# Activation sums dealt out between additions, and two of four weight-quarter sums on VectorE

**Trace summary.** One profiled execution on the slowest core, in us unless ns is written; L12 is line 12 of the kernel. 1 busy time (PEld: TensorE's weight loads), 2 busy tenths in 40 slices (PEclk: granted clock), 3 DMA queues, 4 the chain that ended last, 5 costly groups with the idle time before them and its releaser, 6 DMA issues.

```text
span 1602.3 us, 24059 instructions
## 1 busy us (share of the span) xinstructions
PE 1570.5 (98%) x9272; PEld 1406.5 (88%) x9272; DVE 895.6 (56%) x1364; ACT 604.9 (38%) x1009; POOL 912.5 (57%) x1103
## 2 busy tenths in 40 slices
PE   9999999999799999999999999999999999999998
PEld 5889988988799999999998888878889878888887
DVE  5696357257655656647556746049965753232234
ACT  4422466334242342442542511248853412222222
POOL 2543565336768778768762656354415865555562
PEclk9999999999899999999999999999999999999999
DMA  9473212212042232333352222110003332322221
GB/s 362 184 290 130 92 41 100 84 49 92 27 141 80 83 118 79 119 112 125 105 175 89 84 79 102 66 43 1 2 9 128 130 128 93 105 92 103 80 93 53
DMA packets 50348, 163.15 MB, mean 102 GB/s; under 512 B 6336, under 2 KB 8768, under 8 KB 46656
## 3 DMA queue, kind: packets, MB, share of 16 engines
q1 hardware_dynamic: 50240, 161.68, 28.9%
HBM read 158.78 MB, written 2.10 MB: 100 GB/s over the span
## 4 chain that ended last, share of the span: by engine, by line
PE 88%; DVE 6%; issue 2%; POOL 1%; ACT 1%; DMA 1%; SPq 0%; POOLq 0%; DVEq 0%
PE ps L2103 25%; PE ps L2104 24%; PE ps L2105 24%; PE ps L2742 3%; PE ps L2704 2%; PE ps L2731 1%; PE ps L2609 1%; PE ps L2597 1%; PE ps L2637 1%; DVE mod_acc L1439 1%; PE ps L2421 1%; POOL w_lo L744 1%; DMA mod_big<-w_mod_dram 1%; PE ps L2632 1%; DVE tmp_b L1670 1%
## 5 line engine op out<-in xcount | busy, mean ns | idle before, releaser
L744 POOL TENSOR_TENSOR w_lo<-raw,w_hi 128x256 fp32r<-128x256 f32 x776 | 644.9, 863 | 490.6 <-ACT w_hi L949 359.3
L2103 PE MATMUL ps<-h,w_hi 128*128 128x512 f32 (+2 forms) x1016 | 356.6, 351 | 2.5 <-DVE h L1562 1.3
L2104 PE MATMUL ps<-h,w_lo 128*128 128x512 f32 (+2 forms) x1016 | 354.2, 349 | 0.0
L2105 PE MATMUL ps<-h,w_hi 128*128 128x512 f32 (+2 forms) x1016 | 353.9, 348 | 0.0
L2103 PEld LDWEIGHTS ps<-h,w_hi 128*128 128x128 f32 x1016 | 191.4, 188 | 27.1 <-issue 3.4
L2105 PEld LDWEIGHTS ps<-h,w_hi 128*128 128x128 f32 x1016 | 191.3, 188 | 16.9
L2104 PEld LDWEIGHTS ps<-h,w_lo 128*128 128x128 f32 x1016 | 191.4, 188 | 16.5
L1660 DVE SCALAR_TENSOR_TENSOR xl<-ps,mods,xl 128x384 f32<-128x384 f32 (+2 forms) x144 | 73.0, 539 | 217.6 <-PE ps L2105 216.4
L949 ACT ACTIVATE w_hi<-raw 128x1024 fp32r<-128x1024 f32 x120 | 126.5, 1054 | 113.7 <-PE ps L2105 107.7
L2103 PE MATMUL ps<-hidl,w_hi 128*128 128x384 f32 (+2 forms) x448 | 151.2, 337 | 12.0 <-DVE xc L1660 9.5
L2104 PE MATMUL ps<-hidh,w_lo 128*128 128x384 f32 (+2 forms) x448 | 150.4, 336 | 0.0
(11 more groups left out here) (301 smaller groups left out, 3172.0 us busy)
## 6 DMA issues: line engine op xcount, KB each, us to landing
raw<-units_dram SPq DMA_DIRECT2D x187, 512.0 KB, 3.3
mod_ring<-w_mod_dram SPq DMA_DIRECT2D x96, 256.0 KB, 3.8
mod_big<-w_mod_dram SPq DMA_DIRECT2D x16, 1024.0 KB, 10.1
mod_late<-w_mod_dram SPq DMA_DIRECT2D x8, 1024.0 KB, 7.8
xl<-x_dram SPq DMA_DIRECT2D x2, 2048.0 KB, 8.1
bias<-bias_dram SPq DMA_DIRECT2D x8, 384.0 KB, 3.7
xc<-ctx_dram SPq DMA_DIRECT2D x2, 1024.0 KB, 10.1
out_dram<-out_t SPq DMA_DIRECT2D x16, 128.0 KB, 1.8
```

What stands on the lines that cost most here:

```text
L744: ins = nc.gpsimd.tensor_tensor(w_lo[:, s, sl], src[:, sl], w_hi[:, s, sl].bitcast(F32), op=ALU.subtract)
L2103: mm(out, a[0], b[1], start=start, stop=False, skip_group_check=onto)
L2104: mm(out, a[1], b[0], start=False, stop=False, skip_group_check=onto)
L2105: return mm(out, a[0], b[0], start=False, stop=stop, skip_group_check=onto)
```

**Old kernel.**

| | before |
|---|---|
| median of 3 runs | 1605.53 us (1604.51 to 1607.28) |
| profiled execution, time | 1604.1 us |
| profiled execution, span | 1602.3 us |
| PE (TensorE) busy | 1570.5 us, 98% |
| DVE (VectorE) busy | 895.6 us, 56% |
| ACT (ScalarE) busy | 604.9 us, 38% |
| POOL (GpSimd) busy | 912.5 us, 57% |
| mean granted TensorE clock | 0.995 |

**Reference program.**

```python
def squared_relu_mlp(h, w_in, w_out):
    return jnp.square(jax.nn.relu(h @ w_in)) @ w_out
...
        xl = xl + ml[2] * yl
        xl = xl + ml[5] * squared_relu_mlp(modulate(xl, norm_mlp_g[i], ml[3], ml[4]), w_mlp_in[i], w_mlp_out[i])
        if not last:
            xc = xc + mc[2] * yc
            xc = xc + mc[5] * squared_relu_mlp(modulate(xc, norm_mlp_g[i], mc[3], mc[4]), w_mlp_in[i], w_mlp_out[i])
```

**Change tried.** In block 0, VectorE's activation sums are cut into their single steps (`differ`, `join`, `less`) and placed between the additions of the output tiles. GpSimd's first weight sum of block 1 waits for one low part of the activation sums in place of two. In blocks 2 to 6 the first two weight sums (`outer_sums`) are made by VectorE, ahead of the addition of the last tile of the block before; GpSimd keeps them in block 1, and block 7 had them on VectorE already.

```diff
--- before.py
+++ after.py
@@ -783,7 +783,7 @@
                         raw_here(1)
                         raw_here(3)
                         if b == 1:
-                            pool.wait_ge(t_lo, 2)
+                            pool.wait_ge(t_lo, 1)
                         else:
                             pool.wait_ge(lo_made, M0 + block_first(b - 1) + 4)
                         summed(w_sum, a21, a22, ALU.add)
@@ -791,7 +791,7 @@
                         pool.wait_ge(w_sums, n + 1)
                         summed(a21, a11, a21, ALU.subtract)
 
-                    if b < 7:
+                    if b == 1:
                         outer_sums()
                     low(w, 4)
                     pool.wait_ge(w_sums, n + 2)
@@ -1683,16 +1683,17 @@
                 def half_f(j, i, tok):
                     return (h_lo if i else h_hi)[:, 4 * j:4 * j + 4, tok].bitcast(F32)
 
-                def difference(dst, spare, j0, tok0, j1, tok1):
+                def differ(dst, spare, j0, tok0, j1, tok1):
                     tt(dst, half_f(j0, 0, tok0), half_f(j1, 0, tok1), op=ALU.subtract).then_inc(dsteps, 1)
                     st.n = st.n + 1
                     st.wait(tt(spare, half_f(j0, 1, tok0), half_f(j1, 1, tok1), op=ALU.subtract))
-                    tt(dst, dst, spare, op=ALU.add).then_inc(tf_made, 1)
+
+                def join(dst, other):
+                    tt(dst, dst, other, op=ALU.add).then_inc(tf_made, 1)
 
                 def less(dst, src, n, j, tok):
                     dve.wait_ge(tf_made, n)
                     st.wait(tt(dst, half_f(j, 0, tok), src, op=ALU.subtract))
-                    tt(dst, dst, half_f(j, 1, tok), op=ALU.add).then_inc(tf_made, 1)
 
                 def first_square(i):
                     dve.wait_ge(relu0_made, i + 1)
@@ -1703,7 +1704,8 @@
                     tt(hidl[:, i], hidl_f[:, i], hidh[:, i].bitcast(F32), op=ALU.subtract).then_inc(hq_made, 1)
 
                 dve.wait_ge(h_made, step(1, 1, KT - 1) + 1)
-                difference(t1f[:], t4f[:], 0, H1, 0, H0)
+                differ(t1f[:], t4f[:], 0, H1, 0, H0)
+                join(t1f[:], t4f[:])
                 first_square(0)
                 first_square(1)
                 first_square(2)
@@ -1712,9 +1714,7 @@
                 first_square(3)
                 first_low(3)
                 dve.wait_ge(tf_made, 1)
-                difference(t3f[:], t4f[:], 1, H1, 0, H1)
-                less(t2f[:], t1f[:], 1, 1, H1)
-                less(t4f[:], t2f[:], 3, 1, H0)
+                differ(t3f[:], t4f[:], 1, H1, 0, H1)
 
                 def outer_sums(b):
                     r, n = M0 + block_raw(b), 4 * (b - 1)
@@ -1739,16 +1739,22 @@
                         mod_step(c, k)
 
                 add_tile(0, 0)
+                join(t3f[:], t4f[:])
+                add_tile(0, 1)
+                less(t2f[:], t1f[:], 1, 1, H1)
+                join(t2f[:], half_f(1, 1, H1))
+                add_tile(0, 2)
                 turn_low(0, h_lo[:, 0:4, H1], t1f[:], h_hi[:, 0:4, H1])
+                add_tile(0, 3)
+                less(t4f[:], t2f[:], 3, 1, H0)
+                add_tile(0, 4)
                 turn_low(1, t2l[:], t2f[:], t2h[:])
-                add_tile(0, 1)
-                add_tile(0, 2)
+                add_tile(0, 5)
+                join(t4f[:], half_f(1, 1, H0))
                 turn_low(2, t3l[:], t3f[:], t3h[:])
-                add_tile(0, 3)
-                add_tile(0, 4)
+                add_tile(0, 6)
+                add_tile(0, 7)
                 turn_low(3, t4l[:], t4f[:], t4h[:])
-                for m in range(5, 8):
-                    add_tile(0, m)
                 for b in range(1, BLOCKS):
                     c = MOD_OF[b][0]
 
@@ -1788,6 +1794,8 @@
                                 steps(c, range(6 + m, 7 + m))
                             if m == 4:
                                 extract_late(c, 0)
+                            elif m == 6:
+                                outer_sums(b + 1)
                     elif b == 5:
                         add_tile(b, 0)
                         add_tile(b, 1)
```

**After the run.** The edit cost 1.9% of the run time.

| | before | after |
|---|---|---|
| median | 1606.4 us (4 runs, 1604.51 to 1609.14) | 1635.75 us (4 runs, 1633.31 to 1640.05) |
| ratio after/before | | 1.0188, 95% interval 1.0167 to 1.0208 |
| profiled execution, time and span | 1604.1 and 1602.3 us | 1637.88 and 1636.1 us |
| PE busy | 1570.5 us, 98% | 1583.0 us, 97% |
| DVE / POOL busy | 895.6 / 912.5 us | 915.9 / 872.5 us |

The kernel became 29 us slower, although GpSimd is busy 40 us less. The profiled execution is 33.8 us longer; of the other three runs of the changed kernel one took 1640.05 us, two 1633.31 and 1633.62.

A forecast was written before the change was run, and what follows sets the result against it. The prediction took TensorE, busy 98% of the span, to bound the kernel. Its terms summed as 4 x 5.6 + 7 - 4.5 = +25 us, giving 1630 us, range 1615 to 1641.

The forecast's parts named there:

- The late sums of blocks 2 to 4: First two weight sums, on VectorE behind the addition of tile 6, delay GpSimd's low parts: 5.6 us lost a block.
- the two late starts: In block 2, the second product starts at 508.2 rather than 505.3 us, the third at 514.9, not 512.3.
- Blocks 5 and 6: Same late weight sums on VectorE: 5.6 us lost in block 5, 7 in block 6, where an extraction stands ahead too.
- The first block: Block 0's 9.2 us wait goes, block 1 starts some 10.6 us earlier, GpSimd's chain then paces it: gain 4.5 us.
- the low part for the fifth product: In block 1, GpSimd's low part, done before at about 447.4 us, comes near 450 against TensorE's old start at 454.3.
- The sum: Whole kernel: four blocks at 5.6 us plus 7 in block 6, less 4.5 gained in block 1, gives +25 us.
- The other side: Blocks 2 to 6: if the late sums were hidden, the whole 10.6 us would stay and the kernel end at 1595 us.

The follow-up runs named there:

- The dealing alone: Changed kernel with GpSimd again making all weight sums of blocks 1 to 6, keeping the dealt-out activation sums and first wait on one low part: 1601.92 us against 1605.34.

**Why the prediction was right in its sum, and where it was off.**

**The main cause.** The kernel became 29 us slower because VectorE makes the first two weight sums of blocks 2 to 6 only behind the addition of tile 6, a few us before TensorE needs what GpSimd still has to make of them. GpSimd sat idle for them 20.6 us ahead of each of blocks 2 to 5 and 22.6 us ahead of block 6, and then had a sum and a low part to do before the second product, and again before the third; TensorE waited. With these late sums alone the kernel took 1637.6 us against 1605.3; with VectorE's sums three tiles sooner and everything else as in the change, 1602.1 us. That is about 33 us for the place of two instructions (1635.75 us is 29.4 above its before, 1602.1 is 3.3 below), and nothing measurable for the engine: with the first block's part of the change and the sums left on GpSimd the kernel took 1601.9 us.

**Point by point.** 1630 us was forecast, 1615 to 1641; 1635.75 was measured.

- *The late sums of blocks 2 to 4, 5.6 us each:* right. The losses were 5.8, 5.9 and 5.4 us (the two late starts that the forecast names add up to 5.5). The forecast had the second product 7.0 us into the block (508.2 - 501.19) and the third 13.7 us; the trace has 6.9 and 13.8. The reading that made this work was not a busy share but a count: which instructions stand in GpSimd's list between the released sum and the low part that TensorE waits for, each at 2.8 us alone or 3.6 us and more beside VectorE's modulation steps.
- *Blocks 5 and 6, 5.6 and 7 us:* too small, and this is the step that missed. Block 5 lost 8.9 us and blocks 6 and 7 together 9.5, 18.4 in place of 12.6. The forecast looked at GpSimd's chain alone. The late chain also holds up the transfers: SyncE's list has a weight load, which waits for a low part, ahead of the next modulation weights, and in block 5 these were issued at 719.45 us, 12.8 us after the block began, just past the low part that ended at 719.04 us (before at 694.02 us, 2.3 us in). Blocks 5 and 6 ask VectorE for six modulation steps, not four, ahead of joining the partial products, and the fifth waited. VectorE in block 5:

```profile
711.12 0.92 DVE L1439 SCALAR_TENSOR_TENSOR mod_acc<-mod_ring,cact,mod_acc 128x512 f32<-128x512 f32 x1 [0.21 <-DVE mod_acc L1439]
723.26 7.44 DVE L1439 SCALAR_TENSOR_TENSOR mod_acc<-mod_ring,cact,mod_acc 128x512 f32<-128x512 f32 x1 [11.23 <-DMA mod_ring<-w_mod_dram]
730.92 0.75 DVE L1439 SCALAR_TENSOR_TENSOR mod_acc<-mod_ring,cact,mod_acc 128x512 f32<-128x512 f32 x1 [0.21 <-DVE mod_acc L1439]
731.91 0.97 DVE L1768 TENSOR_TENSOR ps<-ps,hidl_f 128x768 f32<-128x768 f32 x1 [0.24 <-PE ps L2114]
```

  The fifth step waited 11.23 us for its transfer and then took 7.44 us where such a step takes about 0.93; the join of the partial products (L1768) came late, and TensorE waited 1.2 us for it in each of the two blocks, 2.0 us for low parts of the hidden activations in block 5 and 3.1 us for `acc_lo` (the low part of the finished modulation sum) in block 6, on top of the waits for `w_lo` (together 7.4 us). The late transfer alone does not do this. With the late sums and the first block as before, the fifth step of block 6 waited 12.13 us for its transfer just the same, but then took 0.98 us in place of the 7.22 us that it took in the changed kernel:

```profile
796.34 7.22 DVE L1439 SCALAR_TENSOR_TENSOR mod_acc<-mod_ring,cact,mod_acc 128x512 f32<-128x512 f32 x1 [12.13 <-DMA mod_ring<-w_mod_dram]
...
799.55 0.98 DVE L1439 SCALAR_TENSOR_TENSOR mod_acc<-mod_ring,cact,mod_acc 128x512 f32<-128x512 f32 x1 [12.13 <-DMA mod_ring<-w_mod_dram]
```

  The first row is of the changed kernel, the second of the one with the late sums alone. In both, TensorE waited 3.7 us for a `w_lo` in block 6. With the short step it did not wait for the join, and 0.4 us for `acc_lo`, and blocks 6 and 7 lost 5.0 us; with the long step they lost 9.5. In block 5 both of these kernels had a long step (7.44 and 7.03 us) and lost 8.9 and 9.0 us. So most of what was missing comes with the stretched step, which had no term in the sum. Each kernel has one trace, and no run holds the step's length apart from everything else.
- *The first block, -4.5 us:* the mechanism was right, the size too large. The wait of 9.2 us went and block 1 began 10.1 us sooner (10.6 forecast), and block 1 gave most of it back: 7.9 us, so that 2.2 us were left at the start of block 2. TensorE waited 5.0 of these 7.9 us for low parts and was busy 2.9 us longer, at a granted clock of 0.95 in place of 1.00. The dealing alone measured 1601.9 against 1605.3 us, 3.4 us (1.8 to 4.8). The forecast took the low part for the fifth product as what binds; that one came at about 449 us, near the 450 forecast, and nothing waited for it. The ones for the second and third bound: they ended at 436.6 and 443.5 us (432.0 and 437.7 before, when TensorE began the block ten microseconds later). It hadn't looked at ScalarE's list, where the last activation sum's high part, now finished late, stands ahead of block 1's first weight high part; GpSimd idled 4.67 us for that. With that order turned round, and GpSimd making all weight sums, GpSimd's idle time went, but block 1 became only 1.6 us shorter (69.6 for 71.2 us): five groups of GpSimd's chain then needed 21.7 us in place of 18.6 beside VectorE's work. The kernel took 1600.5 us, against 1601.9 without that move, which the intervals do not tell apart.
- *The sum:* the two misses have the same sign, 5.8 us in blocks 5 to 7 and 2.3 us in the first block. Together they are the 8 us between the forecast +25 and the +33 of the profiled execution. By the medians the misses are smaller: the late sums alone cost 32.3 us (29.4 forecast), the dealing alone gained 3.4 (4.5 forecast), together +28.9, and the change measured +29.4.
- *The other side (1595 us, if the sums were hidden):* they can be hidden, three tiles sooner, and the kernel then takes 1602.1 us. The 10.6 us of the first block don't stay even then, as block 1 gives most of them back.

*Why GpSimd's chain is slow there:* four of its instructions take 2.82 us alone and 3.6 to 4.6 us beside VectorE's steps, and with VectorE's sums three tiles sooner, where no modulation step runs beside it, the whole chain ran at 2.82. The Trainium skill, page "SBUF — State Buffer", section "Who interferes with whom", says that a VectorE instruction with two inputs in SBUF contends with a GpSimd instruction that reads SBUF, and that the later of the two blocks until the first is done. The trace agrees that they delay each other: a GpSimd instruction takes 0.70 us alone and about 1.17 us beside VectorE's steps. It does not agree on how long the later one waits: three steps were held not for one GpSimd instruction but for the rest of a run of twelve (7.03 to 7.44 us), and a fourth that also began inside such a run took 0.98 us.

**What to carry to other kernels.**

An engine that idles isn't an engine that is free to receive work late: before moving a producer, write down when its consumer's chain must be finished, and count backwards through every engine's list; here two instructions some 13.5 us sooner on the same engine, ahead of each of five blocks, were worth about 33 us. Work taken off an engine that isn't the bottleneck (GpSimd 912 to 872 us busy) brought nothing. And when a stall in front of the bottleneck is removed, look next at who feeds it behind the stall: of 10.1 us won in front of block 1, 7.9 were lost inside it.

**What the runs showed of the hardware.**

A VectorE step can be held back by a whole run of GpSimd instructions, not just by one. GpSimd's row in block 5, beside the step of 7.44 us (723.26 to 730.70):

```profile
721.77 8.38 POOL L744 TENSOR_TENSOR w_lo<-raw,w_hi 128x256 fp32r<-128x256 f32 x12
```

Twelve instructions, one every 0.70 us, stand back to back until 730.15, and VectorE's step, both of whose tensor inputs lie in SBUF, ends 0.55 us later. The same happens in block 6: a step at 796.34 takes 7.22 us, until 803.56, beside GpSimd's run of twelve that ends at 803.01. With the late sums alone, the step of block 5 took 7.03 us and again ended 0.55 us after the run.

It does not always happen. With the late sums alone, the step of block 6 began at 799.55, 1.7 us into this run:

```profile
797.84 9.76 POOL L744 TENSOR_TENSOR w_lo<-raw,w_hi 128x256 fp32r<-128x256 f32 x12
```

In the changed kernel the held step began 1.7 us into its run too. But this one took 0.98 us, and it was GpSimd that gave way: its twelve instructions needed 9.76 us in place of 8.37. Around 501.50 in the changed kernel both engines went on as well: four GpSimd instructions needed 4.31 us and VectorE's steps about 1.03 us each. So which engine started first does not tell the two outcomes apart, and what does is open. In the kernel before, between 430 and 860 us, no such step took more than 1.29 us. That the memory shared by the two engines is what holds the step is an inference from these coincidences; no run tested it.
